# A two-layer encoder on eight cores: instruction order computed at build time, groups of matmuls in parts, paced loads of x

## The chip, the cores and the metric

One Trainium2 chip. The kernel runs on all 8 of its cores, which form two dies of four; each core does one sequence of the batch and talks to no other. The metric is the device time in microseconds (us) of the slowest core. TensorE (PE), VectorE (DVE), ScalarE (ACT) and GpSimd (POOL) each run their own instruction stream in order; SyncE (SP) and POOL issue the DMAs. An instruction that needs another engine's result waits on a semaphore, and everything behind it on its engine waits with it.

## The reference

Two layers on x of 2048 positions by 2048 channels. Layer 0 mixes positions by gated linear attention (GLA), layer 1 by softmax attention over a band of 9 chunks of 64. Cut to what matters:

```python
for i in range(2):
    h = rmsnorm(x, norm_mix_g[i])
    x = x + (gla_mixer if i == 0 else chunk_relattn_mixer)(h, ...)
    x = x + jnp.square(jax.nn.relu(rmsnorm(x, norm_mlp_g[i]) @ w_up[i])) @ w_down[i]
# gla_mixer: q, k, v, r, z = split(h @ w_in); decay from z; per chunk
#   o = (mask(q_dec k_inv^T)) v + q_dec state;  state = decay * state + k_end^T v
#   o = rmsnorm per head (o) * silu(r);  return o @ w_out
# chunk_relattn_mixer: q, k, v = split(h @ w_in); q, k normed per head;
#   softmax(q k^T + bias[distance]) v per band;  return out @ w_out
```

## The kernel before, in words

Activations lie channels first: 16 chunks of 128 channels on the partitions, positions along the row. The sequence is done in two blocks of 1024 positions (tb 0 and 1), each in two halves of 512 (th). All large products are **dense groups**: 16 matmuls over the 16 chunks into one PSUM bank, 512 columns each (the v projection: 256). A weight tile of 16 x 128 x 256 holds two such column groups; three slots (sb_w0 to 2) take the tiles in turn, loaded from POOL's queue. P1 is a layer's input projection, P3 the output projection and the MLP. The eight stages, in order: P1(0,0); P1(0,1) with GLA of block 0; P3(0,0); P1(1,0) with GLA of block 1; P3(0,1); P1(1,1) with attention of block 0; P3(1,0) with attention of block 1; P3(1,1). In P1(l,tb) and P3(l,tb) l is the layer. Every stage with a mixer runs two independent chains: dense groups, and the mixer's small matmuls with ACT and DVE steps between them. Dense groups have PSUM banks 0 to 3 (`NDB`), the mixer 4 to 7.

`merge` calls the dense groups one after another and, after each, as many mixer steps as keep the two lists in proportion. **The order in which `Sched.add` is called is the order on every engine**; `_finish` turns recorded reads and writes into semaphore waits.

Before the first group, `prep_in` loads x on SP (`load_x`, 8 DMAs of 1 MB) and per chunk and half squares it on ACT, adds the square to an accumulator on POOL (`set_chunk`, L387) and scales it to bf16 on DVE (L393). `make_rstd` reduces the accumulator with a matmul and takes the root on ACT. In P1 `evict` holds the first two groups back until `make_rstd`. A q, k or r group leaves PSUM through DVE (L387, `sb_ST<-ps,sb_rstd`); an r group then takes three ACT steps and a last DVE step (L390, `sb_ST<-sb_ST,sb_gcols`). Its result is stored by SP; SP has 8 DMA slots (`NSLOT`), and a ninth DMA waits for the first. In P1(0,0) `prep_in(1, 1, 1)`, the same for block 1 (its 8 x loads are one list entry), is merged in as if it were a mixer.

GLA names: F1 to F4 make decays and decayed q and k (tiles in sb_XR), `O` the output of a head (banks 4 and 5), `St` updates the state (sb_MX, DVE L390 `sb_MX<-sb_MX,sb_XR,ps`), `N` norms (`sb_ones` matmul, L366). All but `O` take turns on banks 6 and 7. Attention names: `Sx` is q k (banks 6 and 7), then exp on ACT and the bias factor on DVE into one of three sb_MX buffers; `PV` (L1029, and L1030 for the sum) adds into banks 4 and 5, `LAG` = 2 steps behind; `fin` divides, with scratch from the ring `tq` that the dense groups use too.

## Time and profile before

| | |
|---|---|
| runs | 6281.29, 6987.81, 19749.19 us (median 6987.81) |
| profiled execution | 6280.58 us; span of its slowest core, 7: 6279.0 us |
| spans of the cores | 6253.1 to 6279.0 us, granted clock 0.973 to 0.975 of full |
| PE busy | 5845.1 us, 93% of the span |
| DVE, ACT, POOL busy | 1784.7, 1319.9, 610.8 us |
| DMA | 611.22 MB, mean 97 GB/s |

The profiled execution stands beside the lowest of the three runs. All rows below are from its core 7. PE's clock is granted at 2.4 GHz (1.00 in a row) or 1.2 GHz, and a stretch's mean lies between 0.5 and 1. PE's busy time counts a matmul from its start to its modelled end, so it also grows when the clock is low.

### The profile page before, as it was taken

Reading aid. Unit: us, or ns where it says so; the run is one execution under the profiler, and the core shown is the slowest. Engines: PE = TensorE matmul, PEld = TensorE weight load, DVE = VectorE, ACT = ScalarE, POOL = GpSimd, SP = SyncE. Lnnn points to the kernel's source line nnn. Section 1 sums busy time; section 2 is a strip of 40 time slices with the busy share of each in tenths; the row PEclk is TensorE's granted clock in tenths of the full one; section 3 lists DMA queues with packets and bytes.
Section 4 is the critical chain, followed back from the end, with each engine's and each line's share of the span. In section 5 each row is a group of like instructions: output and inputs, shape, how many; then the busy total and the mean of one; then the engine's idle time right before and its main releaser. Section 6 shows DMA issues by size and latency. Waiting matters only on the chain.

```text
span 6279.0 us, 78979 instructions; the slowest of 8 cores (6253.1 to 6279.0 us)
## 1 busy us (share of the span) xinstructions
PE 5845.1 (93%) x29944; PEld 2896.4 (46%) x29944; DVE 1784.7 (28%) x2962; ACT 1319.9 (21%) x2453; POOL 610.8 (10%) x783
## 2 busy tenths in 40 slices
PE   3988979999999878999999877899999999999999
PEld 1744834444444335644444333564444444444444
DVE  3243343212123443322112233343222222221211
ACT  1141242100112433210011144433122220100100
POOL 3110102000002000200000200011000001100000
PEclk9999989999999888999999988999999999999999
DMA  6545535444446333544444744444444448444444
GB/s 160 112 89 115 114 81 124 79 74 77 78 74 136 88 83 87 135 79 74 77 78 74 164 102 91 97 104 95 92 91 95 88 90 197 79 75 75 80 74 114
DMA packets 276881, 611.22 MB, mean 97 GB/s; under 512 B 129974, under 2 KB 188346, under 8 KB 227356
## 3 DMA queue, kind: packets, MB, share of 16 engines
q0 software_dynamic: 64176, 408.22, 36.7%
q1 hardware_dynamic: 212332, 197.96, 10.5%
q8 instruction: 243, 3.98, 0.3%
q14 instruction: 130, 1.06, 0.1%
HBM read 926.08 MB, written 88.21 MB: 162 GB/s over the span
## 4 chain that ended last, share of the span: by engine, by line
PE 84%; DVE 4%; ACT 4%; issue 4%; DMA 3%; SPq 1%; DVEq 0%; ACTq 0%; POOL 0%; POOLq 0%
PE ps L366 80%; ACT sb_ST L380 4%; DVE sb_ST L387 1%; SPq L371 1%; PE ps L1029 1%; PE ps L1030 1%; DVE sb_ST L390 1%; DMA sb_XR<-x 1%; DVE sb_XR L390 1%; DMA sb_XR<-ZT 1%; DVE sb_XR L387 1%; PE ps L842 0%; DVE sb_MX L390 0%; DMA sb_MX<-KN 0%; ACT sb_XR L380 0%
## 5 line engine op out<-in xcount | busy, mean ns | idle before, releaser
L366 PE MATMUL ps<-sb_S,sb_w 128*128 128x512 bf16 x22592 | 5026.7, 383 | 118.4 <-DMA sb_w<-gla_w_in 66.5
L366 PEld LDWEIGHTS ps<-sb_S,sb_w 128*128 128x128 bf16 x22592 | 2220.6, 99 | 2798.6 <-issue 250.6
L387 DVE TENSOR_TENSOR sb_XR<-sb_XR,ps 128x512 f32<-128x512 f32 x640 | 440.3, 688 | 1581.7 <-PE ps L366 1519.4
L380 ACT ACTIVATE sb_S<-sb_ST 128x512 bf16<-128x512 f32 x512 | 323.0, 631 | 2413.4 <-DVE sb_ST L390 2413.4
L390 DVE SCALAR_TENSOR_TENSOR sb_ST<-ps,sb_rstd 128x512 f32<-128x512 f32 x512 | 354.3, 692 | 1272.2 <-PE ps L366 1219.6
L366 PE MATMUL ps<-sb_w,sb_S 128*128 128x256 bf16 x4096 | 479.1, 275 | 0.0
L380 ACT ACTIVATE sb_ST<-sb_ST 128x512 f32<-128x512 f32 (+1 forms) x512 | 323.0, 631 | 587.2 <-DVE sb_ST L387 557.0
L366 PEld LDWEIGHTS ps<-sb_w,sb_S 128*128 128x128 bf16 x4096 | 400.0, 99 | 65.3 <-issue 9.0
L387 POOL TENSOR_TENSOR sb_acc<-sb_acc,sb_ST 128x512 f32<-128x512 f32 x240 | 309.3, 1294 | 658.5 <-ACT sb_ST L380 647.7
L387 DVE TENSOR_TENSOR sb_ST<-ps,sb_rstd 128x512 f32<-128x512 f32 (+2 forms) x260 | 178.5, 688 | 461.8 <-PE ps L366 367.1
L380 ACT ACTIVATE sb_ST<-sb_XR 128x512 f32<-128x512 f32 x240 | 150.7, 630 | 568.2 <-DVE sb_XR L387 496.7
L387 DVE TENSOR_TENSOR sb_MX<-sb_MX 128x384 bf16<-128x384 bf16 (+4 forms) x480 | 178.8, 381 | 294.5 <-ACT sb_MX L380 293.2
L380 ACT ACTIVATE sb_MX<-ps 128x512 bf16<-128x512 f32 x448 | 187.3, 427 | 352.9 <-PE ps L366 352.5
L1029 PE MATMUL ps<-sb_MX 128*128 128x512 bf16 x448 | 136.5, 305 | 97.2 <-DVE sb_MX L387 89.5
L324 POOL DMA_DIRECT2D sb_w<-mlp_w_up x128 | 68.1, 532 | 1591.9 <-PE ps L366 1542.1
L324 POOL DMA_DIRECT2D sb_w<-mlp_w_down x128 | 68.1, 532 | 1585.7 <-PE ps L366 1570.4
L390 DVE SCALAR_TENSOR_TENSOR sb_ST<-sb_ST,sb_gcols 128x512 bf16<-128x512 f32 x128 | 96.2, 751 | 286.0 <-ACT sb_ST L380 243.5
L380 ACT ACTIVATE sb_XR<-ps 128x512 f32<-128x512 f32 (+3 forms) x240 | 123.0, 535 | 240.8 <-PE ps L366 153.8
L393 DVE TENSOR_SCALAR sb_S<-sb_XR,sb_gcols 128x512 bf16<-128x512 f32 x256 | 162.0, 642 | 34.8 <-DMA sb_XR<-x 13.1
L925 POOL CAST sb_MX<-sb_MX 128x512 bf16<-128x512 f32 x120 | 80.4, 671 | 861.0 <-DVE sb_MX L390 805.0
L366 PE MATMUL ps<-sb_XR 128*128 128x512 bf16 (+1 forms) x184 | 85.3, 539 | 71.0 <-DMA sb_XR<-ZT 43.9
L366 PE MATMUL ps<-sb_MX 128*128 128x512 bf16 x448 | 135.0, 304 | 14.2 <-DMA sb_MX<-KN 14.2
(59 smaller groups left out, 1466.6 us busy)
## 6 DMA issues: line engine op xcount, KB each, us to landing
sb_w<-mlp_w_up POOLq DMA_DIRECT2D x128, 1024.0 KB, 8.6
sb_w<-mlp_w_down POOLq DMA_DIRECT2D x128, 1024.0 KB, 8.7
sb_w<-gla_w_in POOLq DMA_DIRECT2D x48, 1024.0 KB, 9.4
sb_w<-att_w_in POOLq DMA_DIRECT2D x48, 1024.0 KB, 9.0
sb_XR<-x SPq DMA_DIRECT2D x32, 1024.0 KB, 28.7
VTOK<-sb_ST SPq DMA_DIRECT2D x64, 256.0 KB, 3.5
sb_w<-gla_w_out POOLq DMA_DIRECT2D x16, 1024.0 KB, 9.6
XT<-sb_XR SPq DMA_DIRECT2D x32, 512.0 KB, 6.1
```

The lines of the kernel that those rows point to most:

```text
L324: sc.add("pool", lambda e, dst=dst, src=ap: e.dma_start(out=dst, in_=src), writes=[("w", slot)], dma=True)
L366: ins = pe.matmul(out, lhsT=l, rhs=r, start=(i == 0), stop=(i == n - 1))
L371: return sc.add(q, lambda e, out=out, in_=in_: e.dma_start(out=out, in_=in_), reads=reads, writes=writes, dma=True)
L380: return e.activation(out=out, in_=in_, func=func, **kw)
L387: sc.add(eng, lambda e: e.tensor_tensor(out=out, in0=a, in1=b, op=op), reads=reads, writes=writes)
L390: sc.add("dve", lambda e: e.scalar_tensor_tensor(out=out, in0=a, scalar=s, in1=b, op0=op0, op1=op1), reads=reads, writes=writes)
L393: sc.add("dve", lambda e: e.tensor_scalar(out=out, in0=a, scalar1=s, scalar2=None, op0=ALU.mult), reads=reads, writes=writes)
L925: sc.add("pool", lambda e, dch=dch: e.tensor_copy(out=G.stbf[:, dch, :], in_=G.st32[:, dch, :]), reads=[("g_st", dch)], writes=[("g_sb", d ...
L1029: pe.matmul(banks[MB[0]][:, c0:c0 + w], lhsT=A.v[p][:, kt - k0, :], rhs=A.pt[ps_][:, 0:w], start=first, stop=final)
L1030: return pe.matmul(banks[MB[1]][:, c0:c0 + w], lhsT=ones_1[:], rhs=A.pt[ps_][:, 0:w], start=first, stop=final)
```

## The change

- **Order.** `add` now only records. `arrange` walks the recorded graph once at build time with an assumed duration for every instruction and DMA, and gives each engine, whenever it is free, the first recorded of its ready instructions: on PE mixer instructions before dense ones, on the others dense ones first. A mixer matmul counts as ready 1.35 us, a mixer step on another engine 0.45 us, after its last input. `settle` then makes the waits as `_finish` did.
- **Parts.** `dmm` cuts a dense group into parts, each an entry of its own that waits only for its own chunks and its own quarter of the weight tile: 8 parts for the first 12 groups of P1(0,0), 4 for every q, k, r, z group beside a mixer in P1 (v: 2), 4 for the first weight tile of each step of P3.
- **Start.** x of block 0 comes by halves of 512 positions; the first three weight tiles come in quarters and stand first on POOL's queue; odd chunks are summed on DVE into a second accumulator; the first 12 groups run half by half; 8 PSUM banks serve stages without a mixer.
- **Paced x.** Later loads of x are cut into pairs of chunks, and each waits for a given dense group (`glog`).
- **Attention.** In block 0 the factor buffers are 7 and `LAG` is 5; `fin` has its own scratch, and the norm of q and k stays in its bank.

POOL at the program's start, before: the last two of 30 sums of squares (`sb_acc`), then the first loads of weight tiles (`sb_w`).

```order
L387 TENSOR_TENSOR sb_acc0<-sb_acc0,sb_ST 128x512
L387 TENSOR_TENSOR sb_acc1<-sb_acc1,sb_ST 128x512
L324 DMA sb_w0<-gla_w_in 128x4096
L324 DMA sb_w1<-gla_w_in 128x4096
L324 DMA sb_w2<-gla_w_in 128x4096
L324 DMA sb_w0<-gla_w_in 128x4096
```

POOL's first rows after:

```order
L403 DMA sb_w0<-gla_w_in 128x1024 x4
L403 DMA sb_w1<-gla_w_in 128x1024 x4
L403 DMA sb_w2<-gla_w_in 128x1024 x2
L499 TENSOR_TENSOR sb_acc0<-sb_acc0,sb_MX 128x512
L403 DMA sb_w2<-gla_w_in 128x1024
L499 TENSOR_TENSOR sb_acc0<-sb_acc0,sb_MX 128x512
L403 DMA sb_w2<-gla_w_in 128x1024
L499 TENSOR_TENSOR sb_acc0<-sb_acc0,sb_MX 128x512 x5
```

The weight loads have moved ahead of the sums, in quarters, and the sums of odd chunks have left POOL.

The same for DVE in P1(0,1) beside GLA of block 0, where r groups leave PSUM; `ps0` to `ps3` are dense banks, `sb_MX<-sb_MX,sb_XR` is the state update. Before:

```order
L390 SCALAR_TENSOR_TENSOR sb_ST<-sb_ST,sb_gcols 128x512
L390 SCALAR_TENSOR_TENSOR sb_XR<-sb_XR 128x128 x8
L387 TENSOR_TENSOR sb_ST<-ps1,sb_rstd1 128x512
L390 SCALAR_TENSOR_TENSOR sb_ST<-sb_ST,sb_gcols 128x512
L390 SCALAR_TENSOR_TENSOR sb_MX<-sb_MX,sb_XR,ps7 128x512
L390 SCALAR_TENSOR_TENSOR sb_MX<-sb_MX,sb_XR,ps6 128x512
L387 TENSOR_TENSOR sb_XR<-ps4,sb_XR 128x512
```

After, from the last state update of the block on:

```order
L507 TENSOR_SCALAR sb_ST<-ps1,sb_rcol1 128x256
L503 SCALAR_TENSOR_TENSOR sb_MX<-sb_MX,sb_XR,ps7 128x512
L499 TENSOR_TENSOR sb_XR<-ps5,sb_XR 128x512
L499 TENSOR_TENSOR sb_S0<-sb_XR 128x512
L507 TENSOR_SCALAR sb_ST<-ps3,sb_rcol1 128x256
L507 TENSOR_SCALAR sb_ST<-ps1,sb_rcol1 128x256
L507 TENSOR_SCALAR sb_ST<-ps3,sb_rcol1 128x256
L499 TENSOR_TENSOR sb_ST<-ps0,sb_rstd1 128x512
L503 SCALAR_TENSOR_TENSOR sb_ST<-sb_ST,sb_gcols 128x512
L499 TENSOR_TENSOR sb_ST<-ps1,sb_rstd1 128x512
L503 SCALAR_TENSOR_TENSOR sb_ST<-sb_ST,sb_gcols 128x512
L499 TENSOR_TENSOR sb_ST<-ps2,sb_rstd1 128x512
```

GLA's steps no longer stand between r groups; the block's last one stands ahead of all of them. On PE its last matmul has moved from after 2048 of the stage's 2080 dense matmuls to after 1440 (second GLA: from 2000 to 1064 of 2048).

PE in P1(1,1) beside attention of block 0 (`sb_S1,sb_w` is a dense group, `sb_ST,sb_ones_128` the norm of q or k, `ps6` and `ps7` are `Sx`). Before:

```order
L366 MATMUL ps3<-sb_S1,sb_w2 128x512 x16
L366 MATMUL ps0<-sb_ST,sb_ones_128 128x512
L1029 MATMUL ps4<-sb_MX 128x512
L1030 MATMUL ps5<-sb_MX,sb_ones_1 128x512
L366 MATMUL ps6<-sb_MX 128x256
L1029 MATMUL ps4<-sb_MX 128x384
L1030 MATMUL ps5<-sb_MX,sb_ones_1 128x384
L366 MATMUL ps7<-sb_MX 128x128
L366 MATMUL ps1<-sb_S1,sb_w2 128x512 x16
L366 MATMUL ps2<-sb_ST,sb_ones_128 128x512
```

After; L1175 and L1176 are `PV`:

```order
L1175 MATMUL ps4<-sb_MX 128x384
L1176 MATMUL ps5<-sb_MX,sb_ones_1 128x384
L461 MATMUL ps1<-sb_S1,sb_w0 128x512 x4
L1175 MATMUL ps4<-sb_MX 128x512
L1176 MATMUL ps5<-sb_MX,sb_ones_1 128x512
L461 MATMUL ps1<-sb_S1,sb_w0 128x512 x4
L461 MATMUL ps7<-sb_MX 128x128
L461 MATMUL ps1<-sb_S1,sb_w0 128x512 x4
L461 MATMUL ps6<-sb_MX 128x512
L1175 MATMUL ps4<-sb_MX 128x384
L1176 MATMUL ps5<-sb_MX,sb_ones_1 128x384
```

A dense group stood whole between two bundles of attention steps; now quarters of it stand between single steps. Counted over PE's stream, mixer matmuls with a wait of their own are 164, 132, 208 and 271 in the four mixer stages before; after, 166, 159, 379 and 305, and 11 more stand at the end of P3(0,1). Rows of PE's order that begin with a wait are 2107 before and 2420 after. In P1(0,0), 120 dense matmuls of 512 columns stand ahead of the reduction of the second half (`sb_acc1,sb_ones_d`), where 32 stood ahead of both reductions.

The diff, cut to its core:

```diff
+    def arrange(self):
...
+            for x in w:
+                if x[0] <= t:
+                    op = x[2]
+                    first = (not op.mix) if e != "pe" else op.mix
+                    c.append((0 if first else 1, op.seq, op))
+            wait[e] = [x for x in w if x[0] > t]
+            x = min(c)
+            c.remove(x)
+            op = x[2]
...
+            if op.isdma:
+                fl = flying[e]
+                if len(fl) >= NSLOT:
+                    t = max(t, fl[len(fl) - NSLOT])
+                op.at = t
+                free[e] = t + (0.55 if e == "pool" else 0.15)
+                bus = max(bus, t + 1.6) + op.size
+                op.end = bus + 0.6
+                fl.append(op.end)
+            else:
+                free[e] = t + op.cost
+                op.end = t + op.cost + (0.16 if e == "pe" else 0.0)
...
+            for s in op.succ:
+                lat = 0.15
+                if s.mix:
+                    lat += 1.2 if s.eng == "pe" else 0.3
+                if op.isdma:
+                    lat += 0.5
+                if op.eng == s.eng:
+                    lat = 0.05
+                r = op.end + lat
+                if op.eng == "pe" and s.eng == "pe":
+                    r = op.at + op.cost
+                if r > s.ready:
+                    s.ready = r
+                s.need -= 1
+                if s.need == 0:
+                    enter(s)
+        order.sort(key=lambda o: (o.at, o.seq))
+        self.order = order
+
...
+    def dmm(out, lhs, rhs, kreads, ws, bank, parts=1):
+        for j in range(parts):
+            ks = range(j * 16 // parts, (j + 1) * 16 // parts)
+            reads = []
+            for k in ks:
+                reads += kreads(k)
+                reads.append(("w", ws, k // 4))
+            op = mm(out, [(lhs(k), rhs(k)) for k in ks], reads, bank, ks[0], 16)
+        glog.append(op)
...
-    def load_x(src, tb, n, deps=None):
-        for g in range(16 // n):
-            sl = slice(g * n, (g + 1) * n)
-            rd = [("XT", tb, c) for c in range(g * n, g * n + n)] if deps else []
-            dma("sp", x_fm[:, sl, :], src[sl, :, tb * TB:(tb + 1) * TB].rearrange("c p t -> p c t"),
-                reads=rd, writes=[("x", c, th) for c in range(g * n, g * n + n) for th in range(NTH)])
-
...
+    def load_pair(src, tb, p, after=()):
+        c = 2 * p
+        rd = [("XT", tb, c), ("XT", tb, c + 1)] if src is XT else []
+        dma("sp", x_fm[:, c:c + 2, :], src[c:c + 2, :, tb * TB:(tb + 1) * TB].rearrange("c p t -> p c t"),
+            reads=rd, writes=[("x", k, th) for k in (c, c + 1) for th in range(NTH)], after=after)
+
+    def load_x_half(tb, th):
+        for c in range(0, NCH, 2):
+            dma("sp", x_fm[:, c:c + 2, th * 512:(th + 1) * 512],
+                XIN[c:c + 2, :, tb * TB + th * 512:tb * TB + (th + 1) * 512].rearrange("c p t -> p c t"),
+                writes=[("x", c, th), ("x", c + 1, th)])
...
-        if c == 0:
+        if two and c % 2 == 1:
+            if c == 1:
+                act(acc2[th], x_fm[:, c, ts], AF.Square, [("x", c, th)], [("acc2", th)])
+            else:
+                pqc[0] = (pqc[0] + 1) % 4
+                sq, key = pq[pqc[0]], ("pq", pqc[0])
+                act(sq, x_fm[:, c, ts], AF.Square, [("x", c, th)], [key])
+                tt(acc2[th], acc2[th], sq, ALU.add, [key, ("acc2", th)], [("acc2", th)])
+        elif c == 0:
...
     def prep_in(tb, si, ri):
         out = []
-        out.append(lambda: load_x(XIN, tb, 2))
+        if tb == 0:
+            out.append(lambda: (load_x_half(0, 0), load_x_half(0, 1)))
+            for th in range(NTH):
+                for c in range(NCH):
+                    out.append(lambda c=c, th=th: set_chunk(si, c, th, GC_MIX[0], True, True))
+            return out
         for c in range(NCH):
+            if c % 2 == 0:
+                out.append(lambda c=c: load_pair(XIN, tb, c // 2, glog[-1:]))
             for th in range(NTH):
-                out.append(lambda c=c, th=th: set_chunk(si, c, th, GC_MIX[0]))
+                out.append(lambda c=c, th=th: set_chunk(si, c, th, GC_MIX[0], True))
         return out
 
-    def list_P1(l, tb, si, ri):
...
+        def begin():
+            for th in range(NTH):
+                make_rstd(ri, th, l == 0 and tb == 0)
+            make_rcol(ri)
...
+        def npart():
+            ngr[0] += 1
+            if l == 0 and tb == 0:
+                return 8 if ngr[0] <= 12 else 1
+            return 4 if ngr[0] <= 3 or mixed else 1
+
+        def dense(out, W, ws, b, cs, ts, th):
+            dmm(out, lambda k: W[:, k, cs], lambda k: hT[:, k, ts], lambda k: [("S", si, k, th)], ws, b, npart())
...
+                out.append((0.0, lambda: grab(range(NWSLOT))))
+                for pc, th in ((0, 0), (1, 0), (0, 1), (2, 0), (1, 1), (2, 1)):
+                    for cc in range(2):
+                        if True:
+                            out.append((1.0, lambda pc=pc, th=th, cc=cc: ggroup(pc, "q", th, cc)))
...
         def outg(pc, cc, th):
+            if xsrc is not None and cc == 0 and th == 0 and pc + 2 < 8:
+                load_pair(xsrc, tb, pc + 2, glog[-1:])
             ws = getw(("out", l, tb, pc))
             W = wslots[ws]
             c = pc * 2 + cc
             b = nb()
-            mm(bank_o(b), [(W[:, k, cc * 128:(cc + 1) * 128], orhs(k, th)) for k in range(NCH)], oreads + [("w", ws)], b)
+            dmm(bank_o(b), lambda k: W[:, k, cc * 128:(cc + 1) * 128], lambda k: orhs(k, th), lambda k: oread(k, th), ws, b,
+                4 if pc == 0 else 1)
...
+            ps_ = n % (7 if tb == 0 else 3)
...
-        LAG = 2
+        LAG = 5 if tb == 0 else 2
...
         for i, (w, f) in enumerate(dense):
+            sc.mix = False
             f()
+            sc.mix = True
...
-    merge(list_P1(0, 0, 0, 0), prep_in(1, 1, 1), start=4)
+    merge(list_P1(0, 0, 0, 0, False), prep_in(1, 1, 1), start=40, tail=40)
+    ndb[0] = 4
+    held["MX"] = [("pq", i) for i in range(4)] + [("acc2", i) for i in range(2)]
     merge(list_P1(0, 1, 1, 1), list_GLA(0, 0), tail=2)
     take(["X"], xkeys)
-    load_x(XIN, 0, 2)
-    merge(list_P3(0, 0, 0, 1, True, True), [])
+    for p in range(2):
+        load_pair(XIN, 0, p, glog[p - 5:p - 4])
+    ndb[0] = 8
+    merge(list_P3(0, 0, 0, 1, True, True, xsrc=XIN), [])
...
```

## Rows read from the trace of the kernel before

**Rows 1.** The page's first two parts: PE's total, and granted clock by 40 slices.

```profile
PE 5845.1 (93%) x29944; PEld 2896.4 (46%) x29944; DVE 1784.7 (28%) x2962; ACT 1319.9 (21%) x2453; POOL 610.8 (10%) x783
PEclk9999989999999888999999988999999999999999
```

**Rows 2.** Busy time by stage, one row for each stage, the start first.

```profile
core 7: us, PE busy (x) PEld busy (x) DVE busy (x) ACT busy (x) POOL busy (x), PEclk, DMA share, GB/s
0.00:66.40 66.40, 0.00 (x0) 0.00 (x0) 41.29 (x38) 20.93 (x33) 43.76 (x37) 1.00 0.54 147
66.40:457.40 391.00, 351.12 (x2100) 205.50 (x2101) 101.38 (x156) 91.31 (x159) 51.70 (x52) 0.97 0.57 117
457.40:989.80 532.40, 450.67 (x2932) 269.29 (x2932) 210.58 (x351) 161.95 (x308) 57.47 (x91) 0.93 0.47 98
989.80:1993.30 1003.50, 997.98 (x4613) 451.83 (x4613) 229.60 (x351) 122.77 (x195) 112.55 (x131) 1.00 0.47 93
1993.30:2573.70 580.40, 484.79 (x2989) 284.38 (x2988) 223.62 (x369) 205.82 (x398) 50.91 (x81) 0.89 0.39 89
2573.70:3575.80 1002.10, 998.34 (x4615) 451.94 (x4614) 229.49 (x351) 122.80 (x195) 112.51 (x131) 1.00 0.48 92
3575.80:4160.50 584.70, 460.07 (x2709) 264.12 (x2708) 187.67 (x401) 247.33 (x502) 22.93 (x42) 0.91 0.47 107
4160.50:5276.60 1116.10, 1105.55 (x5383) 517.85 (x5382) 346.19 (x624) 243.81 (x500) 84.30 (x118) 1.00 0.52 106
5276.60:6279.00 1002.40, 996.58 (x4613) 451.45 (x4611) 214.92 (x321) 103.21 (x164) 74.71 (x100) 1.00 0.44 86
```

**Rows 3.** The same view: dense groups alone, 512 columns, then 256 columns.

```profile
1413.00:1570.00 157.00, 157.00 (x729) 71.16 (x728) 31.70 (x46) 8.53 (x14) 6.34 (x12) 1.00 0.43 77
240.00:300.00 60.00, 60.00 (x552) 53.78 (x550) 10.91 (x23) 11.40 (x24) 10.34 (x11) 1.00 0.52 109
```

**Rows 4.** The start, in order of time, SP's, POOL's and PE's instructions.

```profile
1.98 12.66 SPq L371 DMA_DIRECT2D sb_XR<-x  x8
...
13.88 41.85 POOL L387 TENSOR_TENSOR sb_acc<-sb_acc,sb_ST 128x512 f32<-128x512 f32 x30 [13.19 <-ACT sb_ST L380]
55.68 1.75 POOL L324 DMA_DIRECT2D sb_w<-gla_w_in  x3
...
66.47 9.76 PE L366 MATMUL ps<-sb_S,sb_w 128*128 128x512 bf16 x32 [66.47 <-DMA sb_w<-gla_w_in]
```

**Rows 5.** Two stretches of the start: x loading alone, then weight tiles alone.

```profile
20.00:30.00 10.00, 0.00 (x0) 0.00 (x0) 10.00 (x8) 4.51 (x8) 10.00 (x8) 1.00 0.92 317
60.00:70.00 10.00, 3.53 (x9) 1.31 (x10) 0.00 (x0) 0.00 (x0) 0.00 (x0) 1.00 1.05 154
```

**Rows 6.** In order of time in P1(0,0): SP, DVE and PE.

```profile
94.71 19.62 SPq L371 DMA_DIRECT2D sb_XR<-x  x5
...
141.78 1.29 DVE L387 TENSOR_TENSOR sb_ST<-ps,sb_rstd 128x512 bf16<-128x512 f32 x2 [35.84 <-DMA QT<-sb_ST]
...
142.72 7.45 PE L366 MATMUL ps<-sb_S,sb_w 128*128 128x512 bf16 x24 [26.89 <-DVE sb_ST L387]
```

**Rows 7.** In order of time beside GLA of block 0: DVE, then PE.

```profile
839.05 0.75 DVE L390 SCALAR_TENSOR_TENSOR sb_ST<-sb_ST,sb_gcols 128x512 bf16<-128x512 f32 x1 [2.54 <-ACT sb_ST L380]
...
846.13 0.75 DVE L390 SCALAR_TENSOR_TENSOR sb_ST<-sb_ST,sb_gcols 128x512 bf16<-128x512 f32 x1 [2.27 <-ACT sb_ST L380]
846.80 1.40 DVE L390 SCALAR_TENSOR_TENSOR sb_MX<-sb_MX,sb_XR,ps 128x512 f32<-128x512 f32 x2
...
847.68 0.58 PE L366 MATMUL ps<-sb_XR,sb_ones 128*128 128x128 bf16 x4 [10.92 <-DVE sb_MX L390]
```

**Rows 8.** What PE waited for (us, times, longest) beside attention 0, then 1.

```profile
PE ps L1029 <- DVE sb_MX L387: 83.6, 31, 6.0
PE ps L366 <- ACT sb_ST L380: 22.8, 2, 22.2
...
PE ps L1029 <- DVE sb_MX L387: 5.9, 11, 3.6
```

More of the change, by code:

```diff
@@ L23 @@
 class Op:
-    __slots__ = ("eng", "fn", "waits", "dwaits", "isdma", "sig", "sigcount", "slot", "slotval", "idx", "vc", "vd", "k")
+    __slots__ = ("eng", "fn", "waits", "dwaits", "isdma", "sig", "sigcount", "slot", "slotval", "idx", "vc", "vd", "k",
+                 "deps", "succ", "need", "cost", "mix", "seq", "at", "end", "ready", "size")
 class Sched:
@@ L79, in _merge, with add @@
                 kd[f] = v
-    def add(self, eng, fn, reads=(), writes=(), dma=False):
+    def add(self, eng, fn, reads=(), writes=(), dma=False, cost=0.3, size=0, after=()):
         op = Op()
@@ L494, in list_P1 @@
         hT = sc3(si)
[L495 to L496 removed]
         pend = []
+        ngr = [0]
         def flush():
@@ L884, in fnA @@
                 return ins
-            sc.add("pe", fnA, reads=["g_ki", ("g_qd", p)], writes=[("bank", b)])
+            sc.add("pe", fnA, reads=["g_ki", ("g_qd", p)], writes=[("bank", b)], cost=0.5)
             ma = G.mA
```

406 lines of the change are left out of this document (232 added, 174 removed).

## The prediction

> **What bounds the kernel now.** I read the page's totals first, then busy time by stage, then the waits inside the worst stages. TensorE (PE) is busy 93% of the span, and the second busiest engine, VectorE, 28% [rows 1]: no other engine can be the bound by throughput. The slices of granted clock fall from 9 to 8 in three stretches, the 6th, the 14th to 16th and the 24th and 25th of 40. The stages say which [rows 2]: length less PE busy is 66.4 us before the first matmul, 39.9 in P1(0,0), 81.7 beside the first GLA, 95.6 beside the second, 124.6 beside attention 0, but only 5.5, 3.8, 10.6 and 5.8 in the four P3 stages. The three mixer stages of P1 thus idle 302 us. Their clock means of 0.93, 0.89 and 0.91 add to this: a stretch at 1.2 GHz counts half, so as much as 0.07 x 532.4 + 0.11 x 580.4 + 0.09 x 584.7 = 37 + 64 + 53 = 154 us may be matmuls that ran at half speed (less, where the low clock fell into idle time). Dense groups at 2.4 GHz cost 157 / 729 = 0.2154 us per matmul of 512 columns and 60 / 552 = 0.1087 of 256 [rows 3].
>
> Why PE idles is seen in three places. At the start x comes from 2 us on, but the weight tiles are issued at 55.7, behind 30 sums on POOL that take 41.85 us; PE starts at 66.5 and needs 9.76 us for 32 matmuls, 2.9 more than at full clock [rows 4]. In P1(0,0), PE stands 26.9 us because DVE waits 35.8 for stores of q, whose slots on SP are taken by a burst of x loads [rows 6]. Beside the mixers, an engine in program order is the cause: DVE's last step of an r group waits 2.54 and 2.27 us for ACT, the state update stands behind it, and PE waits 10.9 us for the bank [rows 7]; attention's `PV` waits 31 times, 83.6 us, and one dense group 22.2 for ACT [rows 8].
>
> **The change part by part.** The sum is made against the profiled execution, 6280.6 us, of which 6279.0 are span and 1.6 lie around it. It agrees with the lowest of the three runs; the median, 6987.8, has no trace that I could explain it from.
>
> *Start and P1(0,0)*, 66.4 + 391.0 = 457.4 now. Weight loads move ahead of the sums on POOL's queue and run beside x, so both share the DMA engines. x alone moved 317 GB/s at a busy share of 0.92; weight tiles filled all engines at 154 GB/s [rows 5]. 8.4 MB at 317 take 26.5 us, three tiles of 1.05 MB 20.4, together 47; from 2 us on, x ends at about 49. Its last chunk then needs a square, a sum (41.85 / 30 = 1.4), a matmul and the root: some 4 us, 53. By the order on PE, 120 of the stage's 1056 matmuls of 512 columns stand ahead of that last reduction and run while x comes. The stage is 1056 x 0.2154 + 1024 x 0.1087 = 338.8, with the reductions about 344; less 120 x 0.2154 = 26 leaves 318. I add 3 us for a slow clock as [rows 4] show it after the wait: 53 + 318 + 3 = **374**, 83 less. The 26.9 us of [rows 6] go, as x of block 1 comes in pairs behind given groups. If x and weights hinder each other, or the reductions of eight parts wait one by one, it is up to 10 more; if x lands earlier beside the weights, 10 less. Moving the odd sums to DVE costs nothing: it is busy 41.3 of the 66.4 us there [rows 2], and 14 sums of at most 0.75 (its L390 step in [rows 7]) are 10 more. Behind the weight loads on POOL stand the first sums, two of them between quarters of the third tile; the reduction has time until 49.
>
> *GLA 0.* PE's work at full clock lies between busy time less the whole clock loss and busy time: 413 to 451. I take 415, near the low end, since dense groups are 338.8 of it and the rest, 76, is what the mixer's small matmuls can need. *GLA 1* likewise lies between 421 and 485: 425. *Attention 0* between 408 and 460: 422. What of the waits stays is the open term. The order puts a mixer matmul 1.35 us behind its last input's expected end and fills with parts of four matmuls, 0.86 us, where before a whole group of 3.45 stood. It takes the state updates out from behind the r groups altogether, so the wait of [rows 7] has no place left. For the price of a wait that stays, the trace has two ends: beside attention 1, in P3, 271 waiting matmuls cost 10.6 us in all, 0.04 each [rows 2, 8]; in the three P1 stages 504 cost 302, 0.60 each. I take 0.07, twice the low end, because a P1 stage has fewer dense matmuls to put between than a P3 stage, but the low end is the only one where filler stood ready: 166 x 0.07 = 12 for GLA 0, 12 for GLA 1, 27 for attention 0 with its 379. That makes 427, 437 and 449. With PE full, the clock stays at 1.00, as in every P3 row. Over the whole stream PE's rows with a wait go from 2107 to 2420; dense groups in P3 already begin with a wait each, and their stages idle 4 to 6 us in 288 groups [rows 2], so I cost the added ones at nothing.
>
> The Trainium skill has a rule against this part: "TensorE: Matmul & The Clock Gate", section "A second HAM failure mode: psum-queue depth-cycling", tells of groups that cycle through PSUM banks, with PE idling briefly between them so often that the clock swings between its two levels. By that rule the parts would keep the three stages' clock where it is, and the sum would be up to 154 us more. The trace speaks against it: P3 with attention 1 has mixer matmuls between its groups, and its clock is 1.00 [rows 2].
>
> *The P3 stages* are 4124.1 us and idle 25.7. Paced loads and the first tile in quarters may give back a third: I take 8 us, 4116. Loads of x become single DMAs of 1 MB, each behind a dense group two weight tiles ahead of its use, 27 us of matmuls; one needs 3.3 us at 317 GB/s, more beside weights, so it stays hidden. If it did not, each of 24 would stop one addition.
>
> *Sum:* 374 + 427 + 437 + 449 + 4116 = 5803, and 1.6 around the span: **5805 us**, 7.6% below 6280.6. PE would then be late only for data at the start.
>
> **The rivals.**
>
> *The waits are only moved.* The order is fixed from assumed durations; where ACT or DVE run late, PE, in order, stands at the mixer's matmul while dense parts lie behind it. If half of the 302 + 154 us stays, 228 replace my 51: 5805 + 177 = **5982**. For it: waits in the trace are chains over three engines, whose lateness adds up. Against: the margin of 1.35 us is nearly two DVE steps of 0.75 [rows 7], and even in the shortened stages ACT, the busier of the two beside attention 0, would be at 247.3 / 449 = 55% [rows 2].
>
> *The start is no shorter.* The first groups wait for whatever lands last, and the loads contend: 5805 + 83 = **5888**. Against: POOL's 41.85 us of sums are what delays the tiles now, and they are not in front any more.
>
> *Slower: PE as the mixer's hostage.* Before, mixer steps were spread over the whole stage; now they come first on PE. There are 166 + 159 + 11 + 379 + 305 = 1020 mixer matmuls with a wait of their own. At 0.60 us each, as in the P1 stages before, they cost 612 in place of my 62: 6355, and 6509 if the clock loss comes too, the middle **6430**. It decides from (6281 - 5805 + 62) / 1020 = 0.53 us a wait on. Against: the 0.04 of attention 1, fifteen times less.
>
> *Slower: the clock.* With fuller cores the grant could fall everywhere to the mean of the worst stage, 0.89 [rows 2]: PE's 5743 us become 5743 / 0.89 = **6453**; it decides from 0.914. Against: four P3 stages, four thousand us of dense groups, are granted 1.00 already. The Trainium skill's page "TensorE: Matmul & The Clock Gate" (section "Seeing it yourself") says that a die with three or more cores in dense matmuls is held to 13/16 of the clock, which would give 5743 x 16 / 13 = 7068; no stage of this trace shows that level.
>
> **How the numbers follow.** Chances: forecast 0.80, waits moved 0.10, start no shorter 0.05, hostage 0.03, clock 0.02. The prediction is the forecast's 5805. Below it, all residues at zero (62 us) is the end: 5740, the start's gain of 10 being unlikely at the same time. Above it, residues of 0.18 us a wait, about three times mine, or the unshortened start give 5890 to 5920; I end at 5905, which leaves out the moved waits, both slower cases and a little of the forecast. About 2%, 126 us, is what a measurement of this kernel can tell from no change. The first three cases are faster by more: 0.95; within 2% lie the low ends of the two slower cases, 0.02; slower 0.03.
>
> **What would show it.** The first dense matmul should start near 10 to 15 us in place of 66.5, and the v groups of P1(0,0) should end some 80 us earlier. The clock row should read 9 in nearly all slices after the first. The GLA stages should be 420 to 445 us long with under 25 us idle, attention 0 under 470. `PV`'s 83.6 us of waits should fall to about a quarter. The dense steps must stay at 0.2154 and 0.1087. I am wrong if PE's waits for DVE or ACT in these stages still sum to over 150 us, if x lands after 60 us, or if a clock under 1.00 appears in P3.

## The result, and the profile after

The changed kernel takes 5784.3 us (median of 5781.95, 5783.93, 5784.71 and 6572.56); against before the ratio is 0.921, with a 95% interval of 0.918 to 0.924. 5805 was predicted, 5740 to 5905. Of before's 6280.6 us, 7.6% less was forecast, and 7.9% were measured. Medians also hold executions in which the cores of a die or of both were granted a lower clock: all times and rows below are of executions and cores without that (for `u_parts` spans of the die without it, for `u_pace` rows only up to 2300 us and cores 0, 1, 6 and 7; for `w_late`, whose traced execution of 5824.2 us has it later on, the start of all cores but 2 and 3). The profiled execution is one of 5783.9 us.

The page's first, second and fourth parts, after (PE's total, granted clock by slices, and the chain that ended last by engine; they answer to [rows 1]):

```profile
PE 5701.0 (99%) x29431; PEld 2877.1 (50%) x29948; DVE 1759.9 (30%) x2976; ACT 1303.3 (23%) x2453; POOL 601.8 (10%) x776
PEclk9999999999999999999999999999999999999999
PE 97%; DMA 2%; issue 1%; DVE 0%; SPq 0%; ACT 0%; POOL 0%; DVEq 0%; ACTq 0%; POOLq 0%
```

PE's share went from 93% to 99%, and no slice of the clock is below 9. The same by stage on core 3, whose matmul records are complete (they answer to [rows 2], which are of core 7; the first row ends at the first dense matmul):

```profile
core 3: us, PE busy (x) PEld busy (x) DVE busy (x) ACT busy (x) POOL busy (x), PEclk, DMA share, GB/s
0.00:11.30 11.30, 0.01 (x1) 0.04 (x2) 1.92 (x8) 1.17 (x1) 5.10 (x13) 1.00 0.72 132
11.30:396.60 385.30, 357.45 (x2109) 208.00 (x2110) 138.59 (x206) 113.20 (x199) 75.08 (x72) 1.00 0.72 151
396.60:816.60 420.00, 420.00 (x2929) 265.23 (x2927) 203.13 (x345) 158.32 (x300) 57.78 (x88) 1.00 0.56 119
816.60:1813.80 997.20, 997.20 (x4615) 451.88 (x4615) 229.97 (x352) 122.47 (x195) 113.33 (x132) 1.00 0.46 92
1813.80:2255.70 441.90, 433.81 (x2987) 271.68 (x2986) 219.83 (x371) 202.08 (x400) 55.12 (x84) 0.98 0.58 125
2255.70:3255.00 999.30, 999.30 (x4632) 453.17 (x4631) 232.17 (x357) 125.33 (x204) 113.79 (x132) 1.00 0.46 91
3255.00:3697.30 442.30, 442.30 (x2817) 268.54 (x2817) 199.66 (x445) 259.46 (x550) 23.23 (x43) 1.00 0.61 134
3697.30:4781.00 1083.70, 1083.70 (x5257) 507.80 (x5256) 316.83 (x574) 219.50 (x443) 82.75 (x114) 1.00 0.53 109
4781.00:5782.10 1001.10, 996.71 (x4613) 451.46 (x4611) 214.89 (x321) 102.89 (x164) 75.26 (x100) 1.00 0.44 87
```

| stage, us | before | forecast | after |
|---|---|---|---|
| start and P1(0,0) | 457.4 | 374 | 396.6 |
| P1(0,1), GLA 0 | 532.4 | 427 | 420.0 |
| P1(1,0), GLA 1 | 580.4 | 437 | 441.9 |
| P1(1,1), attention 0 | 584.7 | 449 | 442.3 |
| the four P3 stages | 4124.1 | 4116 | 4081.3 |

The three mixer stages lost 393 us, 8 us of idle time is left in them, and their clock is 1.00, 0.98 and 1.00. All that PE waits for on core 3 (us, times, longest; it answers to [rows 6 to 8]):

```profile
PE ps L461 <- DVE sb_S L507: 33.7, 9, 11.3
PE ps L461 <- ACT sb_ST L492: 7.1, 1, 7.1
PE ps L461 <- DMA sb_w<-gla_w_in: 4.8, 1, 4.8
PE ps L461 <- DMA sb_XR<-ZT: 1.0, 1, 1.0
PE ps L461 <- DVE sb_ST L499: 0.6, 1, 0.6
```

`PV` (L1175) isn't among them any more. The first, third and last rows, 39.1 us, lie in the start; the other two, 8.1 us, beside GLA 1. The start of PE on core 3 in order of time (it answers to [rows 4]):

```profile
11.29 1.87 PE L461 MATMUL ps<-sb_S,sb_w 128*128 128x512 bf16 x4 [11.29 <-DVE sb_S L507]
17.98 1.87 PE L461 MATMUL ps<-sb_S,sb_w 128*128 128x512 bf16 x4 [4.81 <-DVE sb_S L507]
...
41.45 1.86 PE L461 MATMUL ps<-sb_S,sb_w 128*128 128x512 bf16 x4 [3.26 <-DVE sb_S L507]
45.77 10.19 PE L461 MATMUL ps<-sb_S,sb_w 128*128 128x512 bf16 x36 [2.45 <-DVE sb_S L507]
55.80 1.02 PE L461 MATMUL ps<-sb_acc,sb_ones_d 128*128 128x512 f32 x2
...
62.86 9.19 PE L461 MATMUL ps<-sb_S,sb_w 128*128 128x512 bf16 x34 [2.24 <-DVE sb_S L507]
73.22 1.89 PE L461 MATMUL ps<-sb_S,sb_w 128*128 128x512 bf16 x8 [1.18 <-DVE sb_S L507]
75.63 1.89 PE L461 MATMUL ps<-sb_S,sb_w 128*128 128x512 bf16 x8 [0.52 <-DVE sb_S L507]
77.35 1.02 PE L461 MATMUL ps<-sb_acc,sb_ones_d 128*128 128x512 f32 x2
```

PE starts at 11.3 us as forecast, but then gets four matmuls every six microseconds. Six such rows and the one of 36 make 60 matmuls ahead of the first reduction at 55.8; the second reduction, forecast for 53, comes at 77.4, when all 120 early matmuls are done. Two stretches of that time (they answer to [rows 5]):

```profile
10.00:20.00 10.00, 3.73 (x8) 0.88 (x8) 3.10 (x5) 3.58 (x5) 2.31 (x4) 1.00 1.06 199
40.00:50.00 10.00, 6.09 (x15) 1.95 (x16) 6.67 (x7) 3.86 (x7) 4.76 (x4) 1.00 1.00 298
```

While weight tiles and x share the DMA engines, both together write 199 GB/s at a full share; x nearly alone moves 298 again.

### The profile page after: what moved, and what is told of

Same layout as the page of the kernel before. It is cut to its first block, busy times and chain, and to the rows that moved or that the text cites. A ratio compares the mean times of both kernels' runs of the same rounds, so it can differ in the third digit from the quotient of the medians.

```text
span 5782.4 us, 79358 instructions; the slowest of 8 cores (5772.8 to 5782.4 us)
## 1 busy us (share of the span) xinstructions
PE 5701.0 (99%) x29431; PEld 2877.1 (50%) x29948; DVE 1759.9 (30%) x2976; ACT 1303.3 (23%) x2453; POOL 601.8 (10%) x776
## 4 chain that ended last, share of the span: by engine, by line
PE 97%; DMA 2%; issue 1%; DVE 0%; SPq 0%; ACT 0%; POOL 0%; DVEq 0%; ACTq 0%; POOLq 0%
PE ps L461 94%; PE ps L1175 1%; PE ps L1176 1%; DMA sb_XR<-x 1%; PE ps L1047 0%; PE ps L983 0%; DMA VTOK<-sb_ST 0%; PE ps L1043 0%; DMA QN<-sb_ST 0%; DMA XT<-sb_XR 0%; DMA sb_MX<-KN 0%; PE ps L1023 0%; PE ps L1010 0%; DVE sb_S L507 0%; SPq L479 0%
## 5 line engine op out<-in xcount | busy, mean ns | idle before, releaser
L461 PE MATMUL ps<-sb_S,sb_w 128*128 128x512 bf16 x22138 | 4939.4, 379 | 65.1 <-DVE sb_S L507 35.1
L499 POOL TENSOR_TENSOR sb_acc<-sb_acc,sb_ST 128x512 f32<-128x512 f32 x180 | 227.9, 1266 | 383.8 <-ACT sb_ST L492 372.0
L492 ACT ACTIVATE sb_ST<-sb_ST 128x512 f32<-128x512 f32 (+1 forms) x352 | 220.8, 627 | 137.2 <-DVE sb_ST L499 124.6
L499 DVE TENSOR_TENSOR sb_MX<-sb_MX 128x512 bf16<-128x512 bf16 (+5 forms) x494 | 185.8, 386 | 164.1 <-ACT sb_MX L492 159.5
L492 ACT ACTIVATE sb_ST<-sb_XR 128x512 f32<-128x512 f32 x180 | 113.4, 630 | 443.2 <-DVE sb_XR L499 439.9
L492 ACT ACTIVATE ps<-ps 128x512 f32<-128x512 f32 x256 | 149.5, 584 | 138.7 <-PE ps L461 133.7
L1175 PE MATMUL ps<-sb_MX 128*128 128x384 bf16 (+3 forms) x442 | 127.8, 298 | 0.6
L492 ACT ACTIVATE sb_ST<-ps,sb_rcol 128x256 bf16<-128x256 f32 x128 | 60.0, 472 | 296.7 <-PE ps L461 242.0
L507 DVE TENSOR_SCALAR sb_ST<-ps,sb_rcol 128x256 bf16<-128x256 f32 x128 | 61.6, 482 | 212.3 <-PE ps L461 168.1
L1176 PE MATMUL ps<-sb_MX,sb_ones 128*128 128x512 bf16 (+3 forms) x445 | 123.9, 299 | 0.3
```

The costliest lines, as they stand in the source:

```text
L461: ins = pe.matmul(out, lhsT=l, rhs=r, start=(at + i == 0), stop=(at + i == n - 1))
L492: return e.activation(out=out, in_=in_, func=func, **kw)
L499: sc.add(eng, lambda e: e.tensor_tensor(out=out, in0=a, in1=b, op=op), reads=reads, writes=writes, cost=vcost(out) if eng == "dve" else 0. ...
L507: sc.add("dve", lambda e: e.tensor_scalar(out=out, in0=a, scalar1=s, scalar2=None, op0=ALU.mult), reads=reads, writes=writes, cost=vcost(out))
L1175: pe.matmul(banks[MB[0]][:, c0:c0 + w], lhsT=A.v[p][:, kt - k0, :], rhs=A.pt[ps_][:, 0:w], start=first, stop=final)
L1176: return pe.matmul(banks[MB[1]][:, c0:c0 + w], lhsT=ones_1[:], rhs=A.pt[ps_][:, 0:w], start=first, stop=final)
```

## The experiments

Theory: the order did it. An engine no longer stands at an instruction that isn't ready while ready ones are queued behind it. Rivals: the quarters, the attention's depth, the margin or the paced loads did it. The other question is why the start took 23 us more than forecast.

**Each part undone.** The order first:

```diff
     def emit(self, nc, stack):
-        self.arrange()
+        self.order = list(self.all)
         self.settle()
```

> The changed kernel with every engine in recorded order again (the order worked out at build time is taken out, all else stays). Theory, that the order removed the waits: a group's quarters then stand one behind the other with no mixer step between them, so the two GLA stages go back to some 530 and 580 us, attention 0 to 540 to 585, P3 with attention 1 to about 1110; against 5784 that is 112 + 139 + 100 to 142 + 27, so 6160 to 6210, and the granted clock falls below 0.95 in these stages again. Rival, that quarters, more attention buffers and paced loads did it: under 5950. The start is changed as well, since in recorded order the weight tiles stand behind the sums on GpSimd's queue: those are 16 in place of 30, so the first matmul comes at 35 to 45 us in place of 66.5.

Measured: 6196.4 us, in the theory's range; the first dense matmul comes later than expected, at 53.4 us on core 3 and not at 35 to 45. The waits of [rows 7] (for the state update, second row here) and [rows 8] (`PV`, now put down to the division that frees its bank) are back, by the view of PE's waits on core 3 of this kernel:

```profile
PE ps L1175 <- DVE sb_S L499: 71.2, 31, 4.4
PE ps L461 <- DVE sb_MX L503: 65.1, 16, 11.6
```

and two of its stages, P1(1,0) with GLA 1 and P1(1,1) with attention 0, have their low clock again:

```profile
1938.70:2497.20 558.50, 471.22 (x2970) 277.66 (x2971) 222.25 (x367) 200.47 (x393) 49.45 (x79) 0.92 0.39 90
3505.60:4045.50 539.90, 464.42 (x2689) 264.41 (x2690) 186.42 (x399) 239.86 (x497) 19.56 (x37) 0.93 0.45 98
```

All other parts together, in recorded order, are worth 84 us (6280.6 - 6196.4); the order on top of them 412.

```diff
 # u_start, cut: prep_in, npart, w_issue_upto
-            out.append(lambda: (load_x_half(0, 0), load_x_half(0, 1)))
+            for p in range(8):
+                out.append(lambda p=p: load_pair(XIN, 0, p))
...
-                return 8 if ngr[0] <= 12 else 1
+                return 1
...
-            np_ = 4 if i < NWSLOT else 1
+            np_ = 1
...
+                       after=[o for o in sc.all if o.eng == "pool" and not o.isdma][-1:] if i < NWSLOT else ())
```

> Only the start undone: x of block 0 in 8 loads of 1 MB, all 30 sums on GpSimd, the first three weight tiles whole and behind the last sum, the first 12 groups whole. Theory, that the sums on GpSimd held the weights back: first dense matmul at 62 to 68 us, P1(0,0) ends at 450 to 458 in place of 396.6, the other stages stay within 3 us, so 5784 + 58 = 5842 (5830 to 5850). Rival, that loads of x and of weights that share the DMA engines give back most of what the earlier issue won: 5795 to 5815.

Measured: 5798.8 and 5805.8 us, ratio to before 0.924 (0.920 to 0.928). The new start is worth some 15 to 20 us, not 58. Start and P1(0,0) by windows of core 3:

```profile
0.00:64.00 64.00, 5.71 (x20) 3.20 (x20) 40.09 (x38) 23.52 (x38) 43.63 (x37) 0.97 0.54 155
64.00:407.20 343.20, 343.16 (x2084) 204.22 (x2085) 107.02 (x162) 92.51 (x161) 54.34 (x55) 1.00 0.72 147
```

Without the new start PE starts 53 us later and then never stands: 343.2 us where the changed kernel, from 11.3 on, takes 385.3. The rival held: of 53 us that the earlier start won, 42 are given back. Before, the same stage took 391.0 [rows 2]. Paced loads are not what those 48 us need: without them too (`a_order` below, core 7, with this old start) it takes 344.4 from its first dense matmul, and PE never stands. They are the order's, or in part that of the 8 PSUM banks, which no run takes out.

```diff
 # u_margin
-                    lat += 1.2 if s.eng == "pe" else 0.3
+                    lat += 0.0
...
 # u_parts
-            return 4 if ngr[0] <= 3 or mixed else 1
+            return 4 if ngr[0] <= 3 else 1
...
-                lambda k: [("S", si, k, t_ // 4)], ws, b, 2 if mixed else 1)
+                lambda k: [("S", si, k, t_ // 4)], ws, b, 1)
...
 # u_lag
-        LAG = 5 if tb == 0 else 2
+        LAG = 2
...
-            ps_ = n % (7 if tb == 0 else 3)
+            ps_ = n % 3
...
 # u_prio
-                    c.append((0 if first else 1, op.seq, op))
+                    c.append((0, op.seq, op))
```

> The margins of 1.2 us (TensorE) and 0.3 us (other engines) that the planner puts between a mixer step's last input and its own place are set to 0, all else stays. Theory, that the margin absorbs what the planner's durations miss: TensorE then stands at some 0.1 to 0.2 us for each of about 1000 mixer matmuls, 100 to 200 more, so 5880 to 5990, nearly all in the three P1 stages with a mixer. Rival, that the planned durations are good enough by themselves: 5780 to 5800. The slower case of the prediction, TensorE held by each mixer matmul, would be 0.5 us each and give 6300.

Measured: 5800.6 and 5809.5 us, some 20 more, just above the rival's end and far under the theory. On the slowest core PE's waits outside the start add to 29 us, in place of 8: 0.03 us for each of the 1020 waiting mixer matmuls, far from the 0.53 from which the slower case decides.

> Dense groups beside a mixer whole again (one entry of 16 matmuls, 3.45 us, in place of four of 0.86), the worked-out order stays. Theory, that the order does the work and the quarters only refine it: a mixer step waits up to 3.45 us for the group in front of it, but the GLA blocks end after 1440 and 1064 of about 2060 dense matmuls and have room for that; only attention 0, whose steps fill its stage, ends later, so 5790 to 5830. Rival, that the fine filler is what removed the waits: at least a third of the 393 us won in the three stages is lost, 5910 or more.

Measured: spans of 5785 to 5789 us, 3 to 6 more. Whole groups do nearly as well, and the rival is out. The theory holds, at or just under its low end: what is lost lies in the two attention stages, 425.4 and 1105.4 us on core 3 where the changed kernel has 442.3 and 1083.5, together 5 more.

> Only attention 0's depth undone: LAG 2 and 3 factor buffers in place of 5 and 7. In the order alone, attention 0 and the stage after it took 35 us more than in the changed kernel. Theory, that the depth is worth this: 5783 + 25 to 35, 5805 to 5820, with waits of PV and of the dense groups for sb_MX back in P1(1,1). Rival, that quarters alone give the mixer enough to hide behind, as whole groups with the full depth did: 5782 to 5792.

Measured: 5781.2 and 5784.2 us, ratio 0.921 (0.917 to 0.925): no difference. The rival held.

> The planner without its preference: among the instructions that are ready it takes the first recorded one on every engine, and no longer mixer steps first on TensorE and dense steps first elsewhere. All else is the changed kernel. Theory, that it is enough for an engine not to stand at an instruction that isn't ready: mixer steps then run about where they were recorded, behind dense groups that are ready, and the stages stay within 10 us of now; only at the end of a stage the mixer's last steps may be left over, some 5 to 10 us for each, so 5783 to 5815. Rival, that mixer steps must come first on TensorE, since their chain over three engines sets the stage: the stages with a mixer get 20 to 40 us longer, 5850 or more.

Measured: 5778.1 and 5779.8 us, 5 less than with the preference and just under the theory's range; the rival is out. Among ready instructions it hardly matters here which goes first.

**The order alone.** The diffs of `u_start`, `u_parts`, `u_lag` and `u_pace` (below) together, and the quarters in P1(0,0) and P3 taken out as well. The 8 PSUM banks, the loads of x in pairs, `fin`'s own scratch and the norm in its bank stay.

> The worked-out order alone: the start as before, all groups whole, x loads not tied to dense groups, attention 0 with LAG 2 and 3 factor buffers. Theory, that the order does it: 5799 with the start undone, plus at most 30 for all the rest, so 5800 to 5830; the three mixer stages stay at 420 to 455 us and the granted clock at 0.99 or more. Rival 1, that paced loads are needed as well: the x loads of block 1 take SP's slots again and TensorE stands some 27 us in P1(0,0), 5826 to 5850. Rival 2, that attention 0 needs its 7 buffers: its 83.6 us of waits come back in part, 5840 to 5880.

Measured: 5878.8 us, above the theory's range and at the top of rival 2's. So 402 of the 496 us come with the order and the few parts that stay; what these give by themselves wasn't tried (in recorded order all other parts together gave 84). The three mixer stages take 439, 467 and 456 us, where up to 455 was expected, and idle 66 us in all. What is missing shows in PE's waits beside GLA 0 and in DVE's there:

```profile
PE ps L462 <- DVE sb_ST L500: 16.4, 1, 16.4
...
DVE sb_ST L504 <- DMA RT<-sb_ST: 34.0, 2, 27.1
```

and in those beside GLA 1:

```profile
PE ps L462 <- ACT sb_ST L493: 30.2, 2, 25.0
...
DVE sb_ST L508 <- DMA VTOK<-sb_ST: 39.9, 2, 33.0
```

Beside GLA 0 DVE stands 27.1 us for a store of r, its next eviction comes late, and PE stands 16.4 us behind that: the pattern of [rows 6], at another place. Beside GLA 1 it is a store of v, 33.0 us, and PE stands 30.2 in two waits. Rival 1's place was wrong, its mechanism right. The two attention stages are 35 us longer together; `u_lag` and `u_parts` show that neither their depth nor the quarters cost that alone, so either each of the two stands in for the other, or the loads do it; that wasn't tried.

```diff
 # u_pace, cut: three more load_pair calls lose their group
-                out.append(lambda c=c: load_pair(XIN, tb, c // 2, glog[-1:]))
+                out.append(lambda c=c: load_pair(XIN, tb, c // 2))
...
-                load_pair(xsrc, tb, pc + 2, glog[-1:])
+                load_pair(xsrc, tb, pc + 2)
...
```

> Only the pacing undone: loads of x are no longer tied to dense groups and go out as soon as their place in SBUF and a slot on SP are free. Theory, from the order alone, where VectorE stood 27.1 and 33.0 us for stores of RT and VTOK at the end of the two GLA stages and TensorE 16.4 and 30.2 behind it: these waits come back, 5783 + 46 = 5829 (5815 to 5845), and nearly all of it in the two GLA stages. Rival, the price in my prediction, a stall of 27 us in P1(0,0) and 8 us in the P3 stages: 5810 to 5820, with the GLA stages unchanged at 420 and 436 to 442.

Measured: 5850.3 us, 67 more, above both. Each named a part of it. P1(0,0) with the start, GLA 0, P3(0,0) and GLA 1 on core 1:

```profile
0.00:410.30 410.30, 359.29 (x2109) 208.42 (x2110) 158.95 (x214) 117.49 (x199) 77.11 (x85) 0.98 0.67 146
410.30:844.90 434.60, 422.49 (x2930) 265.67 (x2929) 203.44 (x345) 156.91 (x300) 57.77 (x88) 0.98 0.59 130
844.90:1842.10 997.20, 997.20 (x4616) 451.87 (x4616) 230.06 (x352) 122.25 (x195) 113.50 (x132) 1.00 0.43 85
1842.10:2303.20 461.10, 436.24 (x2987) 273.42 (x2986) 220.28 (x371) 201.85 (x400) 55.04 (x84) 0.97 0.56 134
```

and the first, second and fourth of these on the same core of the changed kernel:

```profile
0.00:390.30 390.30, 357.05 (x2108) 207.98 (x2109) 148.22 (x214) 115.12 (x199) 79.73 (x85) 1.00 0.71 154
390.30:810.40 420.10, 420.10 (x2930) 265.29 (x2929) 203.10 (x345) 158.14 (x301) 57.77 (x88) 1.00 0.55 118
1807.60:2247.20 439.60, 431.18 (x2987) 271.30 (x2986) 220.30 (x371) 201.88 (x400) 55.06 (x84) 0.99 0.55 126
```

The GLA stages are 15 and 22 us longer and idle 12 and 25; P1(0,0) with the start is 20 longer (its v groups end 20 us later on the mean of the four cores too); P3(0,0) takes 997.2 us with and without, so pacing gives nothing there, where I had priced it. The other 11 us or so lie behind 2300 us and are not traced.

**The start.** To compare starts I take the mean over cores of when the last v matmul (256 columns) of P1(0,0) begins: 274.4 us in the changed kernel, 289.8 in `u_start`.

```diff
 # w_late, in w_issue_upto
+                       after=[sc.lastw[("x", (0, 8, 14)[i], 0)]] if 0 < i < NWSLOT else ())
...
 # rstd_late, cut, in make_rstd: the first half's root
+        sq_last = [o for o in sc.all if o.eng == "act"][-1:] if two and th == 0 else ()
...
-        act(rstd[ri][:, ts], banks[b][:], AF.Ln, [("bank", b)], [("rstd", ri, th)], bias=EPS)
+        act(rstd[ri][:, ts], banks[b][:], AF.Ln, [("bank", b)], [("rstd", ri, th)], bias=EPS, after=sq_last)
```

> The changed kernel, but the second weight tile is issued only when the fifth pair of x's first half has landed, the third when the whole half has. Theory, that the order of landing makes the start long (while weights load, x comes at some 100 GB/s, so the first half is in at 44 us and 96 of the 120 early matmuls stand behind it): the first half is in at 22 to 28 us, the first reduction at 28 to 35, and the v groups end some 12 to 20 us earlier on the mean of the cores, 5765 to 5772. Rival, that the steps after landing set it (squares, sums and scaling on ScalarE and VectorE, in order behind the first half's root): the v groups end within 4 us of now, 5780 to 5787.

Measured: 5781.0 us. The first reduction comes at 35 to 39 us, a little behind the theory's 28 to 35 and 12 to 20 ahead of the changed kernel's, core by core, but the v groups end only 1.3 us earlier (272.9 against 274.2 on the six cores). The theory, as I put it, falls.

> The changed kernel, but the root of the first half's sums on ScalarE waits until all squares of the second half are done, so that it no longer holds them up (now ScalarE and VectorE stand 8 us, from 50 to 58, before it). Rival of the landing theory, that these steps set the end: the second reduction comes 8 us earlier, TensorE's waits after 56 us (4.6 us) go, 5776 to 5780. Landing theory: TensorE has 36 matmuls to do meanwhile, so the end moves by under 3 us, 5781 to 5787.

Measured: 5784.0, 5785.7 and 5786.9 us. The second reduction's last matmul comes 6 us earlier (mean 69.6 against 76.0), the v groups end 2 us later. From 60 to 70 us on core 7, the changed kernel first, then this one:

```profile
60.00:70.00 10.00, 8.09 (x30) 3.24 (x31) 10.00 (x13) 4.30 (x8) 7.07 (x6) 0.83 0.12 29
60.00:70.00 10.00, 4.92 (x13) 1.64 (x14) 10.00 (x15) 3.30 (x6) 4.31 (x3) 0.62 0.01 2
```

PE runs 13 matmuls there in place of 30, and its granted clock falls further, to 0.62 in place of 0.83; so the trial bears a cost of its own, at most some 3 us (from 56 to 80 us the eight cores are granted 0.79 to 0.86, in the changed kernel 0.93 to 1.00). Even without it the gain of 4 to 8 us isn't there, and that rival falls too: an earlier reduction alone doesn't move the end. What is left is how many dense matmuls PE has done by then, and PE's order allows only the first tile's parts while x comes. The third try changes that order:

```diff
 # own_lanes, cut: in arrange, and landing times of the first loads as traced
+                if op.lane:
+                    own[op.lane] = max(own[op.lane], t + 1.6) + op.size
+                    op.end = own[op.lane] + 0.6
...
+XH0 = (8.0, 6.0, 5.7, 5.7, 5.5, 4.3, 5.5, 1.2)
+XH1 = 1.2
+WQ0 = 5.5
+WQ = 2.85
...
 # in make_rstd and make_rcol
-        b = nb()
+        b = 7 if two else nb()
```

> The changed kernel with a corrected plan of the start: for the first loads the planner's landing times are those of the trace (first half of x to 45 us, second half to 54, quarters of the weight tiles every 2.85 us), and the three sums use bank 7, so that the third weight tile's first group has a bank before the first reduction. Theory, that the start's miss is an order made for loads that land faster than they do (TensorE stood at the next pair's part of the first tile while parts of the second and third tile were ready, 60 matmuls done at 55 us): 74 matmuls stand ahead of the first reduction, some 100 are done by 55 us, and the v groups end 7 to 12 us earlier on the mean of the cores, 5770 to 5777. Rival, that the sum of scaling, sums and evictions on VectorE after landing sets the end: under 3 us, 5780 to 5787.

Measured: 5775.9, 5777.0 and 5779.5 us, ratio 0.920 (0.916 to 0.924); the v groups end 6.1 us earlier (268.3), a little under the theory's 7. By 55 us PE has begun 82 to 92 dense matmuls, where 100 were expected and the changed kernel has 57 to 70. PE on core 1, in order of time:

```profile
17.71 1.87 PE L473 MATMUL ps<-sb_S,sb_w 128*128 128x512 bf16 x4 [4.55 <-DVE sb_S L519]
22.70 5.42 PE L473 MATMUL ps<-sb_S,sb_w 128*128 128x512 bf16 x16 [3.13 <-DMA sb_w<-gla_w_in]
29.37 1.89 PE L473 MATMUL ps<-sb_S,sb_w 128*128 128x512 bf16 x8 [1.26 <-DVE sb_S L519]
...
36.73 6.96 PE L473 MATMUL ps<-sb_S,sb_w 128*128 128x512 bf16 x24 [1.37 <-DMA sb_w<-gla_w_in]
```

Parts of the second and third tile now run between pairs of x, and 74 matmuls stand ahead of the first reduction in place of 60. The loads land as they did (the last quarter of the weights at 43.1 us here, at 44.1 on core 3 of the changed kernel).

```diff
 # dve_sums, on top of own_lanes, in set_chunk
-            tt(acc[th][:], acc[th][:], sq, ALU.add, [key, ("acc", th)], [("acc", th)], eng="pool")
+            tt(acc[th][:], acc[th][:], sq, ALU.add, [key, ("acc", th)], [("acc", th)], eng="dve" if two else "pool")
```

> The kernel with the corrected plan of the start (own_lanes), and in addition all sums of squares of block 0 on VectorE, none on GpSimd. In the changed kernel's start a scaling of 128x512 takes 0.48 us on VectorE alone and up to 1.5 us while GpSimd adds, and VectorE is busy without a gap from 60 to 70 us. Theory, that this contention stretches the steps after landing: 16 sums of 0.69 us are added to VectorE, but about 14 us of stretch go; the second reduction comes at 60 to 64 us in place of 67 on the mean, the v groups end 2 to 5 us earlier, 5771 to 5775. Rival, that landing and TensorE's own order set the end by now: within 2 us of own_lanes, 5775 to 5780. Against both, VectorE with 16 more sums becomes the limit: 5781 to 5786.

Measured: 5773.9 us, the second reduction at 63.2 on the mean (67.3 in `own_lanes`), v groups 4.1 us earlier (264.2): the theory. It is the shortest run of all, 10 us under the changed kernel. That is too little to be told from the times alone; but the v groups, which end 10.2 us earlier, show where it comes from.

## Why the prediction was right in the main, and which of its steps failed

The sum stood on 6280.6 us and not on the median of 6987.8 on record at the time. Its terms missed by +22.6 (the start and P1(0,0)), -7.0, +4.9 and -6.7 (the mixer stages) and -34.7 us (P3), together -20.9. The cause was right; that the total came within 21 us is in part luck, since the two large misses have opposite signs.

**The mixer stages: right, sizes too high.** The sum had 51 us of waits left in them, at 0.07 us for a waiting matmul; 8.1 us are left, 0.012 for each of those 704 matmuls. Without those 51 the stages would come to 415, 425 and 422. They are 420.0, 441.9 and 442.3, because the bounds for PE's work at full clock were loose and because attention 1's first steps now run in attention 0's stage: P1(1,1) has 2817 matmuls where it had 2709, P3(1,0) 5257 in place of 5383. So the two errors, waits too high and work too low, partly cancel. The cause given was the right one (`u_order`: 412 us); the aids named beside it, fine filler and margin, are worth under 6 and about 20 us (`u_parts`, `u_margin`).

**The start: the step that failed.** "120 of the stage's 1056 matmuls of 512 columns stand ahead of that last reduction and run while x comes": they stand there, but only 24 ran before 45.8 us and 60 before 55.8. The reduction came at 77.4 us and not at 53; from there the stage took 319.2 us, where 318 + 3 had been reckoned. So the whole miss lies ahead of it: 60 matmuls still had to run, 13 of the 23 us at 0.2154. The loads' own time was close: 47 us summed, 52 measured (x's last load lands at 54.0 on core 3). "Its last chunk then needs ... some 4 us" failed as well: from some 53 to 77 us DVE, ACT and PE work through the second half, and PE loses 4.6 us to waits after 56. The 14 sums moved to DVE, reckoned at 10 us and at no cost, took 14.1 there, and DVE is busy without a gap from 60 to 70. The v groups end 48 us earlier than before (274.4 against 322.3 on the mean of the cores), not the 80 named as a sign. Of the 61 us that the stage won, 15 us are the new start (`u_start`), where I had 83 - 27 = 56; the rest is the order's. The start being no shorter, as a rival, was thus nearly true of the start alone; it was priced at the whole 83 us, with the stall, which does go.

**Paced loads: not seen in the GLA stages.** I gave them the stall of [rows 6] in P1(0,0) and 8 us in P3. They are worth 67 us: about 20 in P1(0,0), 36 in the GLA stages, none in P3(0,0). Even the 20 hang on the new start: with the old one P1(0,0) has no stall without them either (`a_order`). In the sum this sat hidden in the mixer stages' waits.

**P3: right direction, too small.** The term of 8 us measured 43, the largest miss of the sum. 32 of them are P3(1,0), part of it the 126 matmuls that left it; the other three stages gave 10, and P3(0,0) takes 997.2 us without paced loads too, so that is the order's.

**The rivals.** Waits only moved: 8.1 us over all 1020 waiting matmuls, 0.008 each, so they are gone. Hostage: 0.03 us each without any margin, and mixer steps needn't come first (`u_prio`). Clock: no stage under 0.98. The Trainium skill's page "TensorE: Matmul & The Clock Gate" (section "A second HAM failure mode: psum-queue depth-cycling") tells of a clock that swings where PE idles briefly, and often, between groups that cycle through banks. The rows above show 0.98 to 1.00 with groups in four parts, and only 8 us of idle time, so it didn't bear here. At 0.18 us a wait the upper end of the range would have been 5743 + 184 = 5927, not 5920; nothing rests on it. The pace of dense groups is unchanged; 157 and 60 us of them on core 3, as in [rows 3]:

```profile
1000.00:1157.00 157.00, 157.00 (x729) 71.13 (x728) 31.00 (x45) 8.20 (x13) 5.81 (x11) 1.00 0.42 79
180.00:240.00 60.00, 60.00 (x552) 53.79 (x550) 23.68 (x38) 18.12 (x37) 24.49 (x22) 1.00 0.90 204
```

## What to carry to other kernels

Where in-order engines share one program, look first for an instruction that isn't ready standing in front of ready ones; an order worked out from the dependencies with rough durations removed most of that here (302 us of idle time in three stages fell to 66, and with paced loads and the rest to 8), and finer parts, deeper buffers and priorities added little to it. An earlier first matmul is worth only the work that the order lets the engine do until the loads are in: count that work, and give the planner the durations of loads that share the engines. A burst of loads cost most here where it took the queue's slots from stores that free another engine's buffers, stages away from its own data.
